# Two subtractions and a head's sum of VectorE moved to an earlier group of an attention turn

### Which function is being tuned?

```python
D_MODEL, SEQ, DEPTH, N_HEADS, HEAD_DIM = 1024, 512, 2, 16, 64     # float32

def fox_attention(q, k, v, log_f):          # layer 0; in blocks of 128 queries
    c = cumsum(log_f)
    logits = q @ k.T / sqrt(HEAD_DIM) + c[t] - c[s]        # causal
    return softmax(logits) @ v

def fox_mixer(h, w_in, b_f, w_out):
    q, k, v, z, f = split(h @ w_in)
    return (fox_attention(q, k, v, log_sigmoid(f + b_f)) * silu(z)) @ w_out

def reference(...):
    for i in range(2):                      # 0: fox_mixer, 1: conv_mixer
        x = x + rmsnorm(mixer_i(rmsnorm(x)))
        x = x + sigmoid(rmsnorm(x) @ pe_w_gate[i]) * (p[i] @ pe_w_proj[i])
    return x
```

### What does the change do?

In VectorE's part of a turn, both subtractions that complete `k_st` are issued in group 9; before, one was in group 9 and one in group 10. The sum of a head's two halves (`head_sum`) is issued in the group of `SUM_AT` (9 and 14) and not one group later. Nothing else of VectorE stands in groups 13 to 15 ahead of the second sum, so in the order of instructions only that of head 0 moves: it and the second subtraction now stand ahead of `normalise(7)` and `pt_rest(5)`. No other engine's program is touched.

```diff
-                    if g in (9, 10) and project:
-                        h = g - 9
+                    if g == 9 and project:
                         dve.wait_ge(k_hi_done, m + 1)
-                        own, other = slice(h * DH, h * DH + DH), slice(DH - h * DH, 2 * DH - h * DH)
-                        last = nc.vector.tensor_tensor(k_st[b][h][other, :], scaled[1][own, :],
-                                                       k_st[b][h][own, :], ALU.subtract)
-                        if h == 1:
-                            last.then_inc(qk_ready, 1)
-                    if attend and g - 1 in SUM_AT:
-                        head_sum(SUM_AT[g - 1], m0, jj)
+                        for h in range(2):
+                            own, other = slice(h * DH, h * DH + DH), slice(DH - h * DH, 2 * DH - h * DH)
+                            last = nc.vector.tensor_tensor(k_st[b][h][other, :], scaled[1][own, :],
+                                                           k_st[b][h][own, :], ALU.subtract)
+                        last.then_inc(qk_ready, 1)
+                    if attend and g in SUM_AT:
+                        head_sum(SUM_AT[g], m0, jj)
```

### Where does the old version spend its time?

One profiled execution on the slowest core, in us unless ns is written; L12 is line 12 of the kernel. 1 busy time (PEld: TensorE's weight loads), 2 busy tenths in 40 slices (PEclk: granted clock), 3 DMA queues, 4 the chain that ended last, 5 costly groups with the idle time before them and its releaser, 6 DMA issues.

```text
span 681.0 us, 9410 instructions
## 1 busy us (share of the span) xinstructions
PE 639.6 (94%) x2960; PEld 516.2 (76%) x2960; DVE 420.0 (62%) x797; ACT 339.9 (50%) x582; POOL 324.6 (48%) x416
## 2 busy tenths in 40 slices
PE   4979999999999998999979799999999999999697
PEld 2767778787888786788656578888888888887476
DVE  6657787877877787554868863424333342356865
ACT  7646565665556575365546643323331331555452
POOL 6465454566454566000647737565445641003662
PEclk9999999999999999999999999999999999999999
DMA  6233334433333332053012303332223232350032
GB/s 224 91 101 116 112 105 133 115 101 102 135 107 121 128 107 101 32 185 125 0 32 64 122 31 124 123 123 65 91 90 123 92 123 93 101 178 1 31 105 80
DMA packets 27161, 68.69 MB, mean 101 GB/s; under 512 B 3568, under 2 KB 10096, under 8 KB 27136
## 3 DMA queue, kind: packets, MB, share of 16 engines
q1 hardware_dynamic: 27136, 68.37, 30.7%
HBM read 66.23 MB, written 2.13 MB: 100 GB/s over the span
## 4 chain that ended last, share of the span: by engine, by line
PE 50%; POOL 18%; issue 17%; DVE 10%; ACT 3%; DMA 1%; SPq 0%; POOLq 0%; DVEq 0%; ACTq 0%
PE ps_pj L1080 15%; PE ps_pj L1082 15%; PE ps_pj L1081 15%; POOL w_lo L410 14%; POOL bias L418 3%; DVE act_lo L971 2%; DMA w_raw<-in_weights 1%; DVE xT L967 1%; DVE t_a L976 1%; PE ps_tr L1080 1%; PE ps_tr L1082 1%; PE ps_tr L1081 1%; DVE t_a L1015 1%; DVE t_a L1003 1%; DVE acc L922 1%
## 5 line engine op out<-in xcount | busy, mean ns | idle before, releaser
L410 POOL TENSOR_TENSOR w_lo<-w_raw,w_hi 128x256 fp32r<-128x256 f32 x324 | 263.8, 848 | 124.8 <-ACT w_hi L474 124.8
L1080 PE MATMUL ps_pj<-act_hi,w_hi 128*128 128x512 f32 (+1 forms) x744 | 297.4, 400 | 17.1 <-DVE act_lo L971 10.5
L1082 PE MATMUL ps_pj<-act_hi,w_lo 128*128 128x512 f32 (+1 forms) x744 | 290.2, 390 | 0.0
L1081 PE MATMUL ps_pj<-act_lo,w_hi 128*128 128x512 f32 (+1 forms) x744 | 289.6, 389 | 0.0
L1080 PEld LDWEIGHTS ps_pj<-act_hi,w_hi 128*128 128x128 f32 x744 | 140.7, 189 | 50.3 <-DVE act_lo L971 13.9
L1082 PEld LDWEIGHTS ps_pj<-act_hi,w_lo 128*128 128x128 f32 x744 | 140.3, 189 | 29.9
L1081 PEld LDWEIGHTS ps_pj<-act_lo,w_hi 128*128 128x128 f32 x744 | 140.8, 189 | 24.6
L474 ACT CAST w_hi<-w_raw 128x1024 fp32r<-128x1024 f32 x96 | 99.9, 1048 | 87.2 <-DMA w_raw<-in_weights 73.9
L418 POOL TENSOR_TENSOR bias<-bias,future 128x128 f32<-128x128 f32 x64 | 32.5, 540 | 93.6 <-DMA bias<-negc_scratch 93.6
L527 ACT ACTIVATE logit<-logit,nmax 128x128 f32<-128x128 f32 (+1 forms) x64 | 36.1, 563 | 64.0 <-DVE nmax L808 63.9
L452 POOL TENSOR_TENSOR t_b<-yT,rs 128x512 f32<-128x512 f32 x4 | 7.1, 1766 | 103.7 <-ACT rs L513 103.7
(11 more groups left out here) (143 smaller groups left out, 788.2 us busy)
## 6 DMA issues: line engine op xcount, KB each, us to landing
w_raw<-in_weights SPq DMA_DIRECT2D x100, 512.0 KB, 3.3
bias<-negc_scratch SPq DMA_DIRECT2D x16, 256.0 KB, 7.3
bias<-negc_scratch SPq DMA_DIRECT2D x16, 192.0 KB, 6.2
xT<-in_xT SPq DMA_DIRECT2D x8, 256.0 KB, 6.2
bias<-negc_scratch SPq DMA_DIRECT2D x16, 128.0 KB, 4.8
out<-xT SPq DMA_DIRECT2D x7, 256.0 KB, 2.2
bias<-negc_scratch SPq DMA_DIRECT2D x16, 64.0 KB, 3.3
p_in<-in_pT SPq DMA_DIRECT2D x2, 512.0 KB, 4.3
```

The costliest lines, as they stand in the source:

```text
L410: last = nc.gpsimd.tensor_tensor(w_lo[place % RING][:, tiles], w_raw[stream(place) % RAW][:, tiles], w_hi[place % RING][:, tiles], ALU.sub ...
L1080: nc.tensor.matmul(out, w_h, a[0][:, k, tokens], start=k == first, stop=False)
L1081: nc.tensor.matmul(out, w_h, a[1][:, k, tokens], start=False, stop=False)
L1082: end = nc.tensor.matmul(out, w_l, a[0][:, k, tokens], start=False, stop=k == last)
```

### How long did it take before?

| | before |
|---|---|
| median of 3 runs | 683.36 us (682.8 to 684.4) |
| profiled execution | 682.8 us, span 681.0 us |
| TensorE (PE) busy | 639.6 us, 94% of the span |
| VectorE (DVE) busy | 420.0 us, 62% |
| ScalarE (ACT) busy | 339.9 us, 50% |
| GpSimd (POOL) busy | 324.6 us, 48% |
| busy in 150 to 190 us (attention), of 40 us | PE 39.38, DVE 32.06, ACT 23.70, POOL 24.20 |
| granted TensorE clock | 0.997 of full speed |

### Did it help?

New time over old: 1.0057, so slower.

| | before | changed |
|---|---|---|
| median | 682.88 us (20 runs, 680.0 to 687.2) | 686.9 us (20 runs, 684.3 to 689.5) |
| profiled execution | 682.8 us, span 681.0 us | 686.55 us, span 684.7 us |
| PE, DVE, POOL busy | 639.6, 420.0, 324.6 us | 639.0, 417.5, 322.1 us |

The changed kernel is slower: ratio 1.0057, 95% interval 1.004 to 1.0075, which is 3.9 us.

What follows compares the result with a forecast made beforehand. TensorE sets the attention stage's pace, so added waits lengthen the kernel: stall 1.19 us less 0.18 given back, about 1.0 us in seven turns, plus 0.3 us in the eighth, gives 690.7 us, range 686.0 to 693.5.

Steps and rivals of the forecast that it cites:

- Main cause of the slowdown: VectorE, attention turns: 1.37 us of moved work stands ahead of the scaling of probability tile 7 that TensorE's transposes need.
- a stall of 1.19 us in each of seven turns: TensorE's transposes of tile 7: 1.37 us moved ahead of the scaling, less 0.18 us slack, stalls TensorE 1.19 us.
- Not recovered after that, since VectorE waits for head 1's half and shifts with TensorE: Later in the turn: VectorE waits 2.2 us for head 1's half from TensorE, so the loss of about 1.0 us stays.
- Given back: 0.18 us a turn: One group after the transposes: TensorE's existing 0.18 us wait for the remainder of tile 7 offsets part of the stall.
- The last turn: Eighth attention turn: only the sum moves, where TensorE waits for VectorE anyway; given 0.3 us.
- That sum adds no wait of its own: Head 0's sum on VectorE: ScalarE has copied its half by 193.14, so it causes no extra wait.

### Why was the prediction wrong in size and right in direction?

The forecast was 690.7 us, 7.3 us slower than the kernel before, 7 turns of about 1.0 us and 0.3 us in the last. The kernel took 686.9 us, 3.9 us slower (ratio 1.0057, interval 1.004 to 1.0075).

**Main cause of the slowdown: right, and shown.** The change puts one more subtraction and head 0's sum, 0.69 + 0.68 us, ahead of the scaling of probability tile 7, which TensorE needs for its next transposes. TensorE's wait for that scaling grew from 1.0 to 5.1 us over turns 2 to 7. With the scaling alone put back behind the first subtraction, and both moves kept, the kernel took 679.85 us, ratio 0.9997 (0.9984 to 1.0011) to the kernel before: the loss is gone.

**The step that failed: "a stall of 1.19 us in each of seven turns" was too large.** The forecast took the slack of one turn, 0.18 us, and added the moved time of 1.37 us as though all else on VectorE kept its place against TensorE. The delays that TensorE picked up by these transposes, read from the starts of its instructions in the two traces, run from 0.37 us (turn 6) to 1.5 us (turn 1), 0.86 us in the mean and 6.0 us in sum, where the step gives 8.3 us. Neither the moved work nor the slack explains that. The moved work was longer than forecast, 10.8 us in sum and not 9.6, and the slack smaller: TensorE already stood waiting for this scaling in five of the seven turns, and 0.65 us in sum were free. What lowered the sum is a third term, put at nothing: VectorE came to the moved instructions less late than TensorE had become, by 4.2 us in sum. In turn 5 TensorE enters 1.27 us late and VectorE begins the first subtraction only 0.43 us late. On the way two of its subtractions for `q_lo` took 2.00 us in the kernel before, where they ran beside GpSimd's subtractions from 181.84 to 183.30 us, and 1.37 us in the changed kernel, where GpSimd's ended at 182.73 us and they began at 182.90 us. With GpSimd's work cut down, VectorE came to this point as late as TensorE in each of turns 2 to 7 (1.5 to 1.7 against 1.5 to 1.6 us), so this term hangs on GpSimd.

**"Not recovered after that, since VectorE waits for head 1's half and shifts with TensorE": half right.** TensorE kept its delay between one turn and the next, but VectorE did not. In turn 5 that sum did shift, from 199.29 to 200.80 us. The product behind it (`o_u` by `z_silu`) took 2.00 us in the kernel before, beside GpSimd's subtractions up to 201.47 us, and 0.69 us in the changed kernel, where it began at 201.53 us, after GpSimd's had ended at 200.96. So the next instruction of VectorE, on `v_st`, is only 0.19 us later than before (202.06 to 202.25). VectorE's busy time fell by 2.5 us in all. The Trainium skill, in SBUF — State Buffer, section Who interferes with whom, has a VectorE instruction with two inputs in SBUF contend with a GpSimd instruction that reads SBUF; the 2.00 against 0.69 us of this product, whose inputs both lie there, agree.

**"Given back: 0.18 us a turn": too small, the second term that failed.** That was the recorded idle time ahead of head 1's value products in one turn. What six of seven turns gave back there is 0.41 to 0.60 us, 3.2 us in sum with nothing in turn 7, against 1.3 us by the forecast. The recorded idle time leaves out part of a stop: in the kernel before, the first value product starts 0.57 us after the matmul ahead of it and the second 0.33 us after the first, where the changed kernel has 0.22 and 0.23 us.

**The last turn: 0.46 us against 0.3 us forecast.** The 0.3 us was given without a working. There no subtraction stands ahead of the sum, and VectorE idles 1.29 us for ScalarE's copy of the half. "That sum adds no wait of its own" held in the seven full turns of the changed kernel and not in this one.

**The sum with measured terms:** 6.0 - 3.2 + 0.46 = 3.2 us in the attention stage. The rest of the 3.9 us isn't pinned to an instruction. In the two profiled executions 0.8 us came from a longer stretch of half clock near 390 us (granted clock 0.77 against 0.89 over 15 us, 6.8 against 3.4 us at half clock); a kernel as fast as the one before showed the 6.8 us too. Whether the change makes this stretch more frequent stays open.

**Why the slack was so small: GpSimd.** With GpSimd's low-part subtractions cut to 16 of 128 columns from the second attention turn on, the scaling of tile 7 was ready 1.71 us ahead of its use in turn 5, not 0.18 us, and the kernel before took 677.18 us (ratio 0.9931, 0.9904 to 0.9959). The changed kernel then kept 0.42 us of slack and lost 0.14 us over turns 2 to 7 instead of 1.84 us. So in these turns the moved instructions cost time because contention with GpSimd had already used up the slack in front of them. The whole pair still differed by 2.1 us (ratios 0.9962 and 0.9931 to the kernel before): in the traces, 0.7 us of it was there ahead of the moved instructions, 0.9 us came in turn 1, where GpSimd still had its full work, and 0.8 us in the last turn, where the sum waits for ScalarE's copy.

**Each move by itself.** The subtraction alone cost 1.2 us (ratio 1.0018, 1.0003 to 1.0033) and the sum alone 2.8 us (1.0041, 1.0026 to 1.0056). With one subtraction ahead of it, the sum waits in VectorE's queue for ScalarE's copy of the half, 0.44 us in five of the seven full turns and 1.29 us in the last. This is the likely reason that it is dearer, but no run took that wait away alone. Whether the two costs truly add or rise past a threshold stays open; the intervals allow both.

### What carries over to other kernels?

On an engine that runs its instructions in program order, ask of each instruction you move earlier what it now stands ahead of, and who waits for that: here the same work in another order cost 3.9 us, and moving back one scaling undid it. Read slack in all turns and not in one, count a stop by the starts of the instructions around it and not by the recorded idle time alone, and expect instructions that share a path with another engine to change length as soon as the two are shifted. Where such contention eats the slack, taking it away can be worth as much as the order of instructions: 4.7 us here (2.8 to 6.5), with most of GpSimd's work left out, against 3.9 us (2.7 to 5.1).

### What did the runs show of the hardware that I had not expected?

- A VectorE instruction can last almost three times as long beside GpSimd's: 2.00 us against 0.69 us for a 128x512 product with both inputs in SBUF. The 128x256 scaling that falls beside GpSimd's subtractions (tile 5) took 0.94 us in turn 5 of the kernel before and 0.35 us with GpSimd's work cut to an eighth; it reads one tensor in SBUF and a column of reciprocals, and what it shares with GpSimd was not tested. The sums that take one input from PSUM stayed at 0.67 to 0.70 us throughout. The Trainium skill (SBUF — State Buffer, Who interferes with whom) lets an instruction with at most one SBUF input, outside the two-port modes, go free; these sums agree.
- A stop of TensorE costs more than its recorded idle time: 0.18 us of idle stood for 0.45 us of lost start time at the value products of turn 5 (the first two starts lie 0.57 and 0.33 us behind their predecessors, against 0.22 and 0.23 us in the kernel that didn't stop there).
